# Tiles 2 and 3 take their experts from streamed tables under a gate matrix, in place of gathered rows

## The chip, the cores and the metric

One Trainium2 chip, one of its cores. The metric is device time in microseconds (us) for one execution of the whole program, the median of the timed runs. All data are fp32.

## What is computed

Two layers of a streaming encoder, for 512 prompt tokens and 32 sample tokens with a cache of 256. Each layer adds three things to h:

```
h += W_out [ RMSNorm_h(StickBreaking(q,k,v)) || RMSNorm_g(ChunkMLP(u,v)) ]
h += PEER(RMSNorm(h))                       (product-key single-neuron experts)
h += (p[l] @ W_ple) * sigmoid(RMSNorm(h) @ W_gate + b_gate)
```

The second is what the change touches. Each token has 8 heads; each head picks 16 of 16384 experts by the 16 best sums of two 128-entry score lists, so an expert's number is 128 i1 + i2:

```
q = (xb @ w_q).reshape(t, PEER_HEADS, 2, PEER_DKEY_HALF)
s = jnp.einsum('thpd,hpnd->thpn', q, sub_keys).astype(jnp.float32)
...
g = jax.nn.softmax(sc, axis=-1)
u_sel = jnp.take(u_tab, idx, axis=0)
hid = jnp.einsum('td,thkd->thk', xb, u_sel).astype(jnp.float32)
a = (g * jax.nn.gelu(hid, approximate=False)).astype(xb.dtype)
return jnp.einsum('thk,thkd->td', a, jnp.take(v_tab, idx, axis=0))
```

u_tab and v_tab are 16384 x 1024 per layer, 67 MB each. The outputs are the final norm of h and the new k, v and mlp v rows.

## The kernel before, in words

**Tiles.** The tokens stand in five tiles: 0 to 3 of 128 prompt tokens, and tile 4, the sample's 32 (`SAMPLE`). Group 0 is tiles 0 and 1, group 1 is tiles 2, 3 and 4. Mixers, projections and embedding run per group.

**Order.** One list, `SCHEDULE`, written by `schedule()`, holds all stages in order. Each engine walks through the same list and issues its own part of every stage, with semaphores between engines; so each engine's order is fixed. Stage names that matter here: `squares`/`scale`/`turn` (norm and transposition), `q`, `k`, `v`, `ua`, `va` (projections), `attZ`, `attS`, `attE`, `attP` (attention of one head), `mix*` (chunk MLP), `wout`, `pq` (PEER queries), `score` on PE and `halves`, `sums`, `choice` on DVE (routing of one head of one tile), `ple` and `gate` (embedding), and `peer` (one gather step).

**Experts by gathering.** `ITEMS` lists one entry per layer, tile and head: 8 per prompt tile, 2 for the sample (whose 32 tokens x 8 heads are packed in 128 partitions). A head has 16 steps, one per chosen expert. In step (j, k) POOL issues two indirect DMAs (L789) of 128 rows of 4 KB: the u rows of head j into one of `NU` = 4 buffers, and the v rows of head j-1 into one of `NV` = 5. DVE forms the dot product of each token with its u row (L1162). ACT applies gelu to a head's 16 sums (L1013), DVE multiplies by the gates (L1172). A v row is then added in one of two ways, which `shares()` decides per four rows from the load that the planner puts around them: on PE as a matmul with a diagonal matrix (built by DVE, L1188; matmuls L1433, into the banks `experts`), or on DVE as a scaled addition into h (L1199).

**How work is put beside gathers.** `beside(gathers, work)` spreads a list of other stages evenly over a list of gather steps, by the costs in `LOAD`. In before every stage but the first mixer stands beside gather steps: heads 0 to 3 beside routing, heads 3 to 15 beside the mixers of tile 1 and group 1 and the routing of tiles 1 and 2, then for each group the routing of what is left, the embedding of the other group and the next layer's mixer.

**Weights.** SP loads each weight block of 2 MB (`load_unit`, L681) into one of two slots (`NW` = 2) once the stage that used the slot last is done. Matmuls with weights are `by_token` (L1406, 8 matmuls of 512 columns) and `by_column` (L1416, 8 of 256 or 288 columns). PSUM has eight banks: two for `experts`, five that all other stages take in turn, and `att_out`.

Of the kernel before, what the change touches and what calls it, by code (L numbers as in the profile page):

```python
# [25 lines left out]
U32 = mybir.dt.uint32  # L26
# [4 lines left out]
P = 128  # L31
D = 1024
# [9 lines left out]
W = H * DH  # L42
NKEYS, EXPERTS, TOPK = 128, 128 * 128, 16
# [16 lines left out]
LAGS = {"norm": [1, 1], "k": [1, 2], "va": [1, 3], "wout": [2], "gate": [2]}  # L60
# [170 lines left out]
for l_ in range(L):  # L231
    for g_ in range(2):
        FIRST_ITEM[l_, g_] = len(ITEMS)
        for t_ in GROUPS[g_]:

            ITEMS += [(l_, t_, h_) for h_ in range(2 if t_ == SAMPLE else H)]
ITEM_COUNT = len(ITEMS)
# [29 lines left out]
def beside(gathers, work):  # L267
# [4 lines left out]
    for i, s in enumerate(gathers):  # L272
# [19 lines left out]
        "ple": (2.1, 0), "gate": (7.8, 0), "gateA": (0, 1.5)}  # L292
# [5 lines left out]
LATE = 0.15  # L298
START = 3


def schedule():
# [7 lines left out]
    def behind(item):  # L310
        return (item + 1, ADDED + 1)

    b = [FIRST_ITEM[0, 0], FIRST_ITEM[0, 1], FIRST_ITEM[1, 0], FIRST_ITEM[1, 1], ITEM_COUNT]
# [13 lines left out]
    out += beside(gathers(START, b[1]), attention_stages(0, later, mix_stages(0, later), H + 3)  # L327
                  + output_stages(0, later) + query_stages(0, SECOND_PASS) + routing_stages(0, later)
                  + mixer_stages(0, 1) + routing_stages(0, [2]))
    for k in (1, 2):  # L330
        l = k // 2
        own, other = k % 2, 1 - k % 2
        start, step = behind(b[k])
        late = routing_stages(l, [SAMPLE, 3] if own else [1])
        out += beside(gathers(b[k], start, 0, step), late[:int(len(late) * LATE)])
        out += beside(gathers(start, b[k + 1], step), late[int(len(late) * LATE):]
                      + embedding_stages(0, other) + mixer_stages((k + 1) // 2, other)
                      + routing_stages((k + 1) // 2, [2 if other else 0]))

    start, step = behind(b[3])  # L340
    late = routing_stages(1, [SAMPLE, 3])
    out += beside(gathers(b[3], start, 0, step), late[:int(len(late) * LATE)])
    two, step2 = behind(b[3] + H)
    three, step3 = behind(b[3] + 2 * H)
    end, step4 = behind(ITEM_COUNT)
    out += beside(gathers(start, two, step, step2), late[int(len(late) * LATE):] + embedding_stages(1, 0)
                  + embedding_products(1, 1))
    out += beside(gathers(two, three, step2, step3), embedding_tile(1, 2))
# [21 lines left out]
def bank_uses(s):  # L370
# [7 lines left out]
    if k in ("samZ", "samE"):  # L378
        return [s + (half,) for half in range(2)]
# [1308 lines left out]
```

## Time and profile before

| | us |
|---|---|
| median of 3 timed runs (3724.12 to 3748.42) | 3740.26 |
| span of the profiled execution | 3730.2 |
| PE busy | 2764.3 |
| DVE busy | 2767.5 |
| POOL busy | 2581.7 |
| ACT busy | 863.5 |

The profile is of one execution, apart from the timed runs; the page gives its span from the first to the last instruction, and no separate time for the whole of it. The median of the runs is 10.1 us above that span, which is taken as what lies around it. Engines overlap, so their busy times do not add up to the span. In timelines and groups an fp32 matmul counts as two records of PE (PE are the matmuls, PEld the loads of the stationary operand). PEclk is the granted clock of PE as a share of 2.4 GHz, so 0.50 is 1.2 GHz.

### The profile page before, as it was taken

Reading aid. Unit: us, or ns where it says so; the run is one execution under the profiler, and the core shown is the slowest. Engines: PE = TensorE matmul, PEld = TensorE weight load, DVE = VectorE, ACT = ScalarE, POOL = GpSimd, SP = SyncE. Lnnn points to the kernel's source line nnn. Section 1 sums busy time; section 2 is a strip of 40 time slices with the busy share of each in tenths; the row PEclk is TensorE's granted clock in tenths of the full one; section 3 lists DMA queues with packets and bytes.
Section 4 is the critical chain, followed back from the end, with each engine's and each line's share of the span. In section 5 each row is a group of like instructions: output and inputs, shape, how many; then the busy total and the mean of one; then the engine's idle time right before and its main releaser. Section 6 shows DMA issues by size and latency. Waiting matters only on the chain.

```text
span 3730.2 us, 27568 instructions
## 1 busy us (share of the span) xinstructions
PE 2764.3 (74%) x7340; PEld 1262.9 (34%) x7340; DVE 2767.5 (74%) x6501; ACT 863.5 (23%) x1543; POOL 2581.7 (69%) x2198
## 2 busy tenths in 40 slices
PE   8637768998777777877867779887877776655667
PEld 4413424454322223443422234453422222221222
DVE  0377796687888887677887977888888878766661
ACT  3413212652100003253100142553100012200012
POOL 0066666677678776677777777777787777777772
PEclk9778889998899988988899889988899998877789
DMA  5288998988899999999999999999999999999994
GB/s 196 98 306 315 370 345 332 348 309 324 316 335 334 365 369 403 401 371 366 374 349 364 368 374 390 383 329 362 348 339 349 345 367 365 409 353 353 351 367 137
DMA packets 329970, 1266.53 MB, mean 340 GB/s; under 512 B 37781, under 2 KB 38805, under 8 KB 323161
## 3 DMA queue, kind: packets, MB, share of 16 engines
q0 software_dynamic: 313344, 1140.99, 82.6%
q1 hardware_dynamic: 16472, 123.79, 8.4%
q8 instruction: 61, 1.00, 0.1%
q14 instruction: 93, 0.75, 0.1%
HBM read 1256.96 MB, written 6.82 MB: 339 GB/s over the span
## 4 chain that ended last, share of the span: by engine, by line
POOL 33%; PE 22%; DMA 17%; issue 14%; DVE 11%; ACT 2%; another core or an unknown queue 1%; DVEq 0%; ACTq 0%; SPq 0%; POOLq 0%
POOL urows L789 17%; POOL vrows L789 16%; PE experts L1433 10%; DMA urows<-in_peer_u,idx 9%; DMA vrows<-in_peer_v,idx 7%; PE bank L1406 6%; DVE urows L1162 3%; PE bank L1416 3%; DVE h L1199 1%; DVE diag L1188 1%; DMA vrows<-in_peer_v,idx_sam 1%; DVE work L1072 1%; DVE part L1138 0%; DVE work L1128 0%
## 5 line engine op out<-in xcount | busy, mean ns | idle before, releaser
L1433 PE MATMUL experts<-vrows,diag 128*128 128x512 f32 (+1 forms) x2896 | 1584.8, 687 | 790.3 <-DMA vrows<-in_peer_v,idx 464.4
L1162 DVE CUSTOM_DVE_ANT_0 urows<-urows,xn 128x1024 f32<-128x1024 f32 x1088 | 1325.4, 1221 | 548.9 <-DMA urows<-in_peer_u,idx 470.8
L789 POOL DMA_INDIRECT urows<-in_peer_u,idx x1024 | 1216.3, 1188 | 615.4 <-issue 286.4
L789 POOL DMA_INDIRECT vrows<-in_peer_v,idx x1024 | 1218.2, 1190 | 405.5 <-issue 279.1
L1433 PEld LDWEIGHTS experts<-vrows,diag 128*128 128x128 f32 (+1 forms) x2896 | 561.3, 209 | 1673.7 <-issue 1328.0
L1406 PE MATMUL bank<-weights,xT 128*128 128x512 f32 (+1 forms) x1280 | 575.6, 602 | 4.1 <-ACT xT L849 4.1
L1199 DVE SCALAR_TENSOR_TENSOR h<-vrows,amount,h 128x1024 f32<-128x1024 f32 x364 | 466.3, 1281 | 0.0
L1406 PEld LDWEIGHTS bank<-weights,xT 128*128 128x128 f32 (+1 forms) x1280 | 223.5, 178 | 331.8 <-issue 325.8
L840 ACT ACTIVATE work<-bank 128x256 f32<-128x256 f32 (+3 forms) x100 | 42.2, 424 | 976.7 <-PE bank L1604 464.4
L1416 PE MATMUL bank<-xT,weights 128*128 128x288 f32 (+2 forms) x896 | 197.6, 384 | 14.8 <-ACT xT L849 6.1
L1416 PEld LDWEIGHTS bank<-xT,weights 128*128 128x128 f32 x896 | 163.0, 208 | 52.8 <-issue 8.2
L1188 DVE TENSOR_TENSOR diag<-ident,amount 128x512 f32<-128x512 f32 x256 | 176.3, 689 | 2.2
L1013 ACT ACTIVATE act_hid<-hid 128x16 f32<-128x16 f32 x68 | 14.6, 215 | 470.1 <-DVE hid L1162 402.9
L789 POOL DMA_INDIRECT vrows<-in_peer_v,idx_sam x64 | 71.0, 1109 | 42.3 <-PE experts L1433 29.8
L840 ACT ACTIVATE routing<-bank 128x288 f32<-128x288 f32 (+4 forms) x66 | 25.8, 400 | 294.3 <-PE bank L1416 166.7
L998 ACT ACTIVATE ex<-best,negm 128x16 f32<-128x16 f32 (+1 forms) x80 | 24.2, 303 | 292.4 <-DVE negm L1108 280.1
L1260 DVE SCALAR_TENSOR_TENSOR work<-bank,work 128x128 f32<-128x128 f32 (+3 forms) x64 | 31.1, 485 | 81.9 <-ACT work L947 75.9
L1604 PE MATMUL bank<-weights,routing 64*128 64x128 f32 (+1 forms) x320 | 74.7, 330 | 21.9 <-remote 11.0
L1162 DVE DVE_READ_ACCUMULATOR2_ANT hid<- 128x1 f32 x1088 | 88.2, 81 | 0.0
L849 ACT ACTIVATE xT<-bank,gains 128x128 f32<-128x128 f32 (+1 forms) x240 | 61.9, 363 | 109.2 <-PE bank L1381 94.3
L947 ACT ACT_TABLE_LOAD x66 | 84.7, 1283 | 1.2
L789 POOL DMA_INDIRECT urows<-in_peer_u,idx_sam x64 | 71.0, 1110 | 19.5 <-issue 19.5
(139 smaller groups left out, 2364.1 us busy)
## 6 DMA issues: line engine op xcount, KB each, us to landing
weights<-in_w_in SPq DMA_DIRECT2D x20, 2048.0 KB
weights<-in_w_out SPq DMA_DIRECT2D x10, 2048.0 KB
weights<-in_w_peer_q SPq DMA_DIRECT2D x10, 2048.0 KB
urows<-in_peer_u,idx POOLq DMA_INDIRECT x1024
vrows<-in_peer_v,idx POOLq DMA_INDIRECT x1024
weights<-in_w_ple_gate SPq DMA_DIRECT2D x8, 2048.0 KB
weights<-in_w_ple SPq DMA_DIRECT2D x4, 1024.0 KB
weights<-in_sub_keysT SPq DMA_DIRECT2D x5, 512.0 KB
```

Of the source, the lines that this page charges most:

```text
L789: pool.indirect_dma_start(out=rows[:, where, :], out_offset=None, in_=table, in_offset=bass.IndirectOffsetOnAxis(ap=index, axis=0))\
L840: act.activation(out, banks[BANK[use]][0:rows, 0:cols], func, **kw)\
L849: last = act.activation(out[:, k, :], banks[BANK[use]][:, P * k:P * k + rows], ACT.Copy, scale=gains[:, l, gain, k0 + k:k0 + k + 1])
L947: last = act.activation(x, x, ACT.Ln, bias=1.0)
L1072: mark(dve.match_replace(c, a[:, 0:8], b, BELOW))
L1162: dve.tensor_tensor_reduce(row, row, xn2[:, t, :], 1.0, 0.0, ALU.mult, ALU.add, hid[:, j % 2, k:k + 1]).then_inc(dotted.sem, 1)
L1188: dve.tensor_tensor(diag[:, m % ND, :, 0:ROWS[t]], where[:, :].unsqueeze(1).to_broadcast(full), amount[:, j % 2, QUARTER * q:QUARTER * q + ...
L1199: dve.scalar_tensor_tensor(out=h[:, t, :], in0=vrows[:, n % NV, :], scalar=amount[:, j % 2, k:k + 1], in1=h[:, t, :], op0=ALU.mult, op1=AL ...
L1406: last = pe.matmul(b[0:r, :], xT[:, k, x_cols:x_cols + r], w[:, k, :], start=(k == 0), stop=(stop and k == KD - 1))
L1416: last = pe.matmul(b[:, 0:cols], w[:, k, P * block:P * block + P], xT[:, k, c0:c0 + cols], start=(k == 0), stop=(k == KD - 1))
L1433: last = pe.matmul(experts[c][0:ROWS[t], :], diag[:, (4 * j + q) % ND, k % QUARTER, 0:ROWS[t]], vrows[:, n % NV, 512 * c:512 * c + 512], s ...
L1604: last = pe.matmul(b[0:r, NKEYS * p:NKEYS * p + NKEYS], queries[lo:lo + DH, :], subT[lo:lo + DH, e, :], start=True, stop=True)
```

## The change

Tiles 2 and 3 no longer gather. `ITEMS` keeps tiles 0 and 1 and the sample, 18 heads per layer in place of 34. For tiles 2 and 3 together (256 tokens) every expert is computed:

- Routing of tiles 2 and 3 ends in `sel`: i1, i2 and gate of each token's 128 choices, no index. PE transposes them (`hotT`).
- For half of the i1 values at a time (`CHUNKS` = 2), and 8 tokens per block, DVE writes one-hot rows of i1 times the gate (`hot1`, 8 x 64 columns) and of i2 (`hot2`, 8 x 128 columns), and PE multiplies them for each token into a 128 x 64 block of gates, which ACT copies out (`hot`, `gm`, 32 blocks per half).
- Then for each i1: `U` is 8 matmuls of 256 columns with a 128-expert block of the transposed u table, ACT applies gelu, `mask` multiplies by the gates on DVE, and `V` is 4 matmuls of 512 columns that add into four PSUM banks over all 128 values. `flush` adds these banks to h.
- The tables are streamed by SP in blocks of 512 KB into the two weight slots, cut in eight (`SLOTS`): four for u, four for v. The gate matrix (128 x 16384 values) takes the place of the buffers that the mixers use (`kT`, `v`, `xs`, `mlp` and others), so mixers and this stage exclude each other. A host-side layout `peer_uT` is added.
- The order: heads 3 to 7 stand beside the mixers of tile 1 and group 1 and all their routing; the rest of layer 0 (146 gather steps) beside its dense stage; 14 steps beside layer 0's first embedding and layer 1's first mixer; heads 18 to 25 beside the rest of the routing, the second embedding and mixer; 178 steps beside the second dense stage. The last embeddings and final norms follow after all gathers.

```
+def dense_stages(l):
+    out = []
+    for c in range(CHUNKS):
+        blocks = [(l, c, b) for b in range(BLOCKS)]
+        out += in_turns([("hot",) + x for x in blocks], [("gm",) + x for x in blocks])
+        tiles = [(l, n) for n in range(CHUNK * c, CHUNK * c + CHUNK)]
+        out += in_turns(*([(k,) + x for x in tiles] for k in ("U", "mask", "V")), behind=LAGS["V"])
+    return out + [("flush", l)]
...
+        "hotT": (0.5, 0), "hot": (0, 2.6), "gm": (1.9, 0), "U": (2.2, 0), "mask": (0, 0.5), "V": (1.8, 0),
+        "flush": (0, 2.8)}
...
+    out += beside(gathers(START, MIDDLE[0]), attention_stages(0, later, mix_stages(0, later), H + 3)
                   + output_stages(0, later) + query_stages(0, SECOND_PASS) + routing_stages(0, later)
-                  + mixer_stages(0, 1) + routing_stages(0, [2]))
...
+                  + mixer_stages(0, 1) + routing_stages(0, GROUPS[1]) + turned[0])
+    out += beside(gathers(MIDDLE[0], last, 0, step), dense_stages(0))
...
+    out += beside(gathers(last, nxt, step), embedding_stages(0, 0) + mixer_stages(1, 0) + route[:ready])
+    middle = nxt + MIDDLE[1]
+    out += beside(gathers(nxt, middle), route[ready:] + embedding_stages(0, 1) + mixer_stages(1, 1)
+                  + routing_stages(1, GROUPS[1]) + turned[1])
+    last, step = behind(ITEM_COUNT)
+    out += beside(gathers(middle, last, 0, step), dense_stages(1))
+    out += [("finalparams",)]
+    out += embedding_stages(1, 0) + embedding_stages(1, 1)
...
+            def load_table(l, n, table):
...
+                elif table == "u":
+                    eng.wait_ge(*products_done.after(("U", l, n - DEEP)))
+                else:
+                    eng.wait_ge(*dense_added.after((l, n - DEEP)))
...
+                    mark(dve.tensor_tensor(one, iota[:, CHUNK * c:CHUNK * c + CHUNK].unsqueeze(1).to_broadcast(full),
+                                           hotT[:, 0, at].unsqueeze(2).to_broadcast(full), ALU.is_equal))
+                    dve.tensor_tensor(hot2[:, m % 2, :].rearrange("p (a n) -> p a n", a=BLOCK),
+                                      iota[:, :].unsqueeze(1).to_broadcast([P, BLOCK, P]),
+                                      hotT[:, 1, at].unsqueeze(2).to_broadcast([P, BLOCK, P]), ALU.is_equal)
+                    settle()
+                    dve.tensor_tensor(one, one, hotT[:, 2, at].unsqueeze(2).to_broadcast(full), ALU.mult)\
+                        .then_inc(hots_made.sem, 1)
...
+                    dve.wait_ge(*act_read.after(("U", l, n)))
+                    x = hid_dense[:, m % NA, :]
+                    dve.tensor_tensor(x, x, gates3[:, :, n % CHUNK], ALU.mult).then_inc(masked.sem, 1)
...
+                    for k in range(BLOCK):
+                        last = pe.matmul(out[:, CHUNK * k:CHUNK * k + CHUNK], hot2[:, m % 2, P * k:P * k + P],
+                                         hot1[:, m % 2, CHUNK * k:CHUNK * k + CHUNK], start=True, stop=True)
...
+                    pe.wait_ge(s_in[to], slot_in(l, n))
...
+                    for k in range(KD):
+                        last = pe.matmul(out[:, 0:DCOLS], w[:, k, :], xT[:, k, 0:DCOLS], start=(k == 0),
+                                         stop=(k == KD - 1))
...
+                    pe.wait_ge(*masked.after((l, n)))
+                    pe.wait_ge(s_in[to], slot_in(l, n))
+                    for k in range(len(DENSE)):
+                        for c in range(2):
...
+                            last = pe.matmul(out[:, :], hid_dense[:, m % NA, P * k:P * k + P],
+                                             streams[:, to, 512 * c:512 * c + 512], start=(n == 0), stop=(n == P - 1))
```

On PE, before, in layer 0 where tile 2's experts are added while the sample and tile 3 are routed (`experts` are the banks that gather the v rows, line 1604 are the score matmuls):

```order
L1433 MATMUL experts<-vrows,diag 128x512 x14
L1604 MATMUL bank<-weights,routing 32x128 x2
L1433 MATMUL experts<-vrows,diag 128x512 x12
L1604 MATMUL bank<-weights,routing 32x128 x2
L1433 MATMUL experts<-vrows,diag 128x512 x12
```

In the changed program, layer 0, in the dense stage (line 1818 is U, 1831 is V, 1595 the expert rows of tile 1; `weights` holds the streamed blocks, `routing` the hidden values):

```order
L1818 MATMUL bank<-xT,weights 128x256 x8
L1831 MATMUL bank<-weights,routing 128x512 x4
L1818 MATMUL att_out<-xT,weights 128x256 x8
L1831 MATMUL bank<-weights,routing 128x512 x4
L1818 MATMUL bank<-xT,weights 128x256 x8
L1831 MATMUL bank<-weights,routing 128x512 x4
L1595 MATMUL experts<-vrows,diag 128x512 x2
```

PE's rows of gathered experts, 12 to 14 matmuls between two scores, have given way to 12 matmuls per index, with a gathered row only now and then.

On DVE, in the changed program, at the start of layer 0's dense stage (lines 1462 to 1468 are one block's one-hot rows, 1291 a dot product, 1317 a diagonal matrix):

```order
L1462 TENSOR_TENSOR routing<-iota,hotT 128x512
L1464 TENSOR_TENSOR work<-iota,hotT 128x1024
L1468 TENSOR_TENSOR routing<-routing,hotT 128x512
L1291 ISA urows,hid<-urows,xn 128x1024
L1291 ISA hid 128x1
L1317 TENSOR_TENSOR diag<-ident,amount 128x512
```

About one dot product stands there per one or two blocks; in before the routing's steps stood in that place.

At the end of PE's program, before, the last groups' embedding stood between gathered rows:

```order
L1433 MATMUL experts<-vrows,diag 32x512 x6
L1406 MATMUL bank<-weights,xT 128x512 x4
L1433 MATMUL experts<-vrows,diag 32x512 x8
L1406 MATMUL bank<-weights,xT 128x512 x4
L1629 MATMUL bank<-routing,ones_row 128x512
```

In the changed program it follows the last V:

```order
L1831 MATMUL bank<-weights,routing 128x512 x12
L1779 MATMUL bank<-weights 128x512 x8
L1543 MATMUL bank<-ident,gates 128x128 x16
L1568 MATMUL bank<-weights,xT 128x512 x8
L1791 MATMUL bank<-routing,ones_row 128x512
L1568 MATMUL bank<-weights,xT 128x512 x8
```

No gathered row stands among the products of the last embeddings (lines 1779, 1568 and 1791) any more.

## Rows read from the trace of the kernel before

**Rows 1.** The page: slices of DMA, packets, queue of the gathers

```profile
DMA  5288998988899999999999999999999999999994
DMA packets 329970, 1266.53 MB, mean 340 GB/s; under 512 B 37781, under 2 KB 38805, under 8 KB 323161
...
q0 software_dynamic: 313344, 1140.99, 82.6%
```

**Rows 2.** The page: the chain that ended last, by line

```profile
POOL urows L789 17%; POOL vrows L789 16%; PE experts L1433 10%; DMA urows<-in_peer_u,idx 9%; DMA vrows<-in_peer_v,idx 7%; PE bank L1406 6%; DVE urows L1162 3%; PE bank L1416 3%; DVE h L1199 1%; DVE diag L1188 1%; DMA vrows<-in_peer_v,idx_sam 1%; DVE work L1072 1%; DVE part L1138 0%; DVE work L1128 0%
```

**Rows 3.** The page: groups of instructions; busy us, mean ns, idle before and releaser

```profile
L1433 PE MATMUL experts<-vrows,diag 128*128 128x512 f32 (+1 forms) x2896 | 1584.8, 687 | 790.3 <-DMA vrows<-in_peer_v,idx 464.4
L1162 DVE CUSTOM_DVE_ANT_0 urows<-urows,xn 128x1024 f32<-128x1024 f32 x1088 | 1325.4, 1221 | 548.9 <-DMA urows<-in_peer_u,idx 470.8
...
L1199 DVE SCALAR_TENSOR_TENSOR h<-vrows,amount,h 128x1024 f32<-128x1024 f32 x364 | 466.3, 1281 | 0.0
...
L1188 DVE TENSOR_TENSOR diag<-ident,amount 128x512 f32<-128x512 f32 x256 | 176.3, 689 | 2.2
```

**Rows 4.** Windows: stretch, length, busy us by engine, clock, DMA share, GB/s

```profile
0.00:177.00 177.00, 129.21 (x431) 79.57 (x432) 30.75 (x96) 73.06 (x132) 3.98 (x21) 0.87 0.38 142
177.00:325.00 148.00, 74.15 (x195) 33.69 (x193) 114.95 (x365) 11.90 (x30) 95.02 (x83) 0.78 0.86 314
...
633.00:1035.00 402.00, 347.11 (x1184) 183.45 (x1183) 310.05 (x637) 157.03 (x242) 277.44 (x224) 0.91 0.90 328
...
1086.00:1380.00 294.00, 213.14 (x450) 81.76 (x448) 248.79 (x794) 28.48 (x63) 230.21 (x195) 0.92 0.97 356
```

**Rows 5.** Timeline of PE: start us, length us, line, out<-in, records

```profile
29.69 7.07 PE L1416 MATMUL bank<-xT,weights 128*128 128x256 f32 x32
36.59 7.03 PE L1406 MATMUL bank<-weights,xT 128*128 128x512 f32 x16
...
53.02 20.77 PE L1406 MATMUL bank<-weights,xT 128*128 128x512 f32 x48
...
803.72 1.95 PE L1573 MATMUL bank<-mlp,wsT 128*128 128x64 f32 x16
805.50 3.65 PE L1433 MATMUL experts<-vrows,diag 128*128 128x512 f32 x8
...
814.50 3.67 PE L1573 MATMUL bank<-mlp,wsT 128*128 128x64 f32 x16
```

**Rows 6.** Windows of PE at work without gaps, and with

```profile
20.00:74.00 54.00, 52.62 (x154) 29.96 (x153) 1.38 (x2) 5.39 (x10) 1.09 (x1) 1.00 0.45 164
100.00:150.00 50.00, 31.57 (x97) 19.49 (x96) 14.22 (x36) 27.73 (x50) 0.00 (x0) 0.69 0.25 93
```

**Rows 7.** Groups by form, DVE and ACT

```profile
L1132 DVE TENSOR_TENSOR work<-work,topi 128x256 f32<-128x256 f32 x128 | 48.6, 421 | 1.2
...
L840 ACT ACTIVATE work<-bank 128x256 f32<-128x256 f32 x64 | 24.5, 384 | 696.5 <-PE bank L1604 343.5 <-issue 256.3 <-DVE work L1092 96.7
```

**Rows 8.** Windows for one tile alone: urows, diag (DVE is third), then bank

```profile
1086.00:1380.00 294.00, 119.00 (x98) 115.18 (x97) 0.92 0.97 356
...
1086.00:1380.00 294.00, 201.94 (x394) 75.44 (x392) 16.50 (x24) 0.92 0.97 356
...
325.00:1035.00 710.00, 334.33 (x1266) 199.24 (x1266) 25.91 (x45) 62.30 (x162) 0.88 0.90 331
1380.00:1888.00 508.00, 223.61 (x728) 132.09 (x728) 10.98 (x24) 42.25 (x118) 0.87 0.99 380
1983.00:2596.00 613.00, 296.01 (x965) 146.18 (x966) 20.47 (x34) 54.01 (x141) 0.92 0.97 367
2897.00:3730.20 833.20, 117.90 (x296) 48.74 (x296) 0.00 (x0) 25.48 (x69) 0.84 0.91 339
```

**Rows 9.** DMA issues: KB each, median us to landing

```profile
h<-in_x SPq DMA_DIRECT2D x4, 512.0 KB, 10.4
```

**Rows 10.** The chain in order of time, its longest wait for u rows

```profile
397.30 16.56 DMA urows<-in_peer_u,idx
```

More of the change, by code:

```diff
@@ L234 @@
         for t_ in GROUPS[g_]:
-            ITEMS += [(l_, t_, h_) for h_ in range(2 if t_ == SAMPLE else H)]
+            if t_ not in DENSE:
+                ITEMS += [(l_, t_, h_) for h_ in range(2 if t_ == SAMPLE else H)]
 ITEM_COUNT = len(ITEMS)
+def dense_stages(l):
[6 more added lines that the diff above has]
+    return out + [("flush", l)]
 def items_in_tile(t):
@@ L326, in schedule @@
     out += beside(gathers(1, START), route[two:])
-    out += beside(gathers(START, b[1]), attention_stages(0, later, mix_stages(0, later), H + 3)
+    turned = {l: [("hotT", l, t) for t in DENSE] for l in range(L)}
+    sample = FIRST_ITEM[0, 1]
+    last, step = behind(sample)
+    out += beside(gathers(START, MIDDLE[0]), attention_stages(0, later, mix_stages(0, later), H + 3)
                   + output_stages(0, later) + query_stages(0, SECOND_PASS) + routing_stages(0, later)
-                  + mixer_stages(0, 1) + routing_stages(0, [2]))
@@ L330, in schedule @@
[L330 to L348, printed above, removed]
-    out += beside(gathers(three, end, step3, step4), embedding_tile(1, 3))
@@ L375, in bank_uses @@
     if k in ("q", "k", "kt", "v", "ua", "va", "attZ", "attT", "mix", "mixT", "wout", "pq", "score", "ple",
-             "gate"):
+             "gate", "hotT", "gm", "U"):
         return [s]
+    if k == "V" and s[2] == 0:
+        return [("acc", s[1], n) for n in range(4)]
     if k in ("samZ", "samE"):
@@ L438 @@
 UNIT_NUMBER = {u: n for n, u in enumerate(UNITS)}
+AFTER_DENSE = {}
+for l_ in range(L):
+    after_ = SCHEDULE[SCHEDULE.index(("flush", l_)):]
+    AFTER_DENSE[l_] = UNIT_NUMBER[next(weight_unit(s) for s in after_ if weight_unit(s) is not None)]
 NORMS = [s[1:] for s in SCHEDULE if s[0] == "squares"]
@@ L597, in encoder @@
         packed = sem("packed")
+        s_in = [sem(f"s_in{n}") for n in range(SLOTS)]
         u_in = [sem(f"u_in{n}") for n in range(NU)]
@@ L752, in _ @@
                 if u is not None and LAST_STAGE[u] == s and UNIT_NUMBER[u] + NW < len(UNITS):
-                    load_unit(UNIT_NUMBER[u] + NW)
+                    n = UNIT_NUMBER[u] + NW
+                    if n in DELAYED:
+                        for k in range(2):
+                            for table in "uv":
+                                load_table(DELAYED[n], 2 * (n - AFTER_DENSE[DELAYED[n]]) + k, table)
+                    else:
+                        load_unit(n)
             for n in range(2):
@@ L1145, in choose @@
                     settle()
[L1146 removed]
+                    dve.tensor_tensor(idx[0:r, row, at], part[0:r, 0, :], part[0:r, 1, :], ALU.add)\
                         .then_inc(routed.sem, 1)
@@ L1229, in _ @@
                             dve.wait_ge(final_in, 16)
-                        out = xn2[0:r, t, :] if what == "ffn" else xs[0:r, n % 2, :]
+                        out = xn2[0:r, ROW_OF[t], :] if what == "ffn" and t not in DENSE else xs[0:r, n % 2, :]
                         dve.scalar_tensor_tensor(out=out, in0=h[0:r, t, :], scalar=scale, in1=g_row[0:r, :],
@@ L1445, in _ @@
                     pe.wait_ge(*normed.after(s[1:]))
-                    src = xn2[0:r, t, :] if what == "ffn" else xs[0:r, NORM_NUMBER[s[1:]] % 2, :]
+                    src = xn2[0:r, ROW_OF[t], :] if what == "ffn" and t not in DENSE else xs[0:r, NORM_NUMBER[s[1:]] % 2, :]
                     for half in range(2):
```

231 lines of the change are left out of this document (188 added, 43 removed).

## The prediction

> **What bounds the kernel now.** I read the page's head first, to see which resource is full. The DMA engines are: nine tenths or more in nearly every slice, 340 GB/s over the span, and 1140.99 of 1266.53 MB go through the queue of the gathers (q0) [rows 1]. PE and DVE are each busy for 74%, so neither is full, but neither has much to give. The chain of waits comes second: its largest parts are the two gather lines on POOL (17% and 16%), and behind them what waits for rows to land [rows 2]. The groups say who waits: the expert matmuls were held 464.4 us by v rows, the dot products 470.8 us by u rows [rows 3]. Last I cut the span into stages. Where only gathers and routing run, a head of 16 gather steps takes 49 us (294 us for six, 1086 to 1380) at a DMA share of 0.97; beside the mixers (633 to 1035) it is 57 us at 0.90 [rows 4]. So in before, time is 68 heads of about 50 us, plus 177 us ahead of them and some 65 us behind.
>
> **What the change removes.** Of 34 heads per layer it keeps 18: tiles 0 and 1 and the sample's two. 1024 of 2176 gathers go, at 0.524 MB each 537 MB, and with them 512 dot products of 1.22 us, 128 diag builds of 0.69 us and 512 row additions. If nothing came in, that would be 32 heads x 50 us = 1600 us.
>
> **What it adds, per layer.** The clock decides the price on PE, so I take rows at the full 2.4 GHz. An fp32 matmul stands as two records (a projection of 8 matmuls shows x16). Forty-eight records of 128x512 in a row take 20.77 us: 0.43 us each, 0.86 us a matmul. Thirty-two of 128x256 lie between 29.69 and 36.59 us: 0.216 and 0.43 us. Sixteen of 128x64 lie between 803.72 and 805.50 us: 0.111 each, and the same line needs twice that where the clock is at 1.2 GHz (814.50) [rows 5]. In the stretch 20 to 74 us PE works for 52.6 of 54 us with the granted clock at 1.00, so back-to-back products hold it [rows 6].
> - U: 8 matmuls of 256 columns, 3.45 us. V: 4 of 512, 3.43 us. Together 6.9 us, 128 times: 881 us of PE.
> - gm: 64 blocks of 8 matmuls of 64 columns, 1.78 us each: 114 us of PE.
> - hot: on DVE two operations of 512 columns (0.69 us, as the diag build [rows 3]) and one of 1024. No row has that comparison with 1024 columns; the dot product and the scaled addition of that length bound it, 1.22 and 1.28 us [rows 3], or 1.38 us as twice the 512. I take 1.25. Neighbours on DVE start some 0.08 us before the last one's stated end, so a block is 2.4 to 2.6 us; with 2.5 it is 160 us.
> - mask: 256 columns on DVE, 0.42 us as the routing's 256-column product [rows 7], 54 us in all. It reads the gates with a step of 64 elements, which no row shows. At three times the price it would be 1.3 us per index, and DVE has 6.9; nothing comes of it.
> - ACT empties the banks: 128 x 0.38 us for 256 columns [rows 7], and 64 x 0.77 at most for 512, twice that: under 100 us beside 881. Hidden.
> - Streams: 256 loads of 0.524 MB, 134 MB. Hidden, if they land in time; see the rivals.
>
> **Stage by stage.** Engines work in program order, and the new order separates the stages: the dense stage starts only when the last head is routed and the mixers' buffers are free. So I sum stages, and in each take the engine that has most.
> - A, up to head 3: the same instructions, 325 us [rows 4].
> - B, heads 3 to 7 beside the mixers of tiles 1 to 4 and now the routing of tile 3 and the sample too. Before, 13 heads, up to 1086 us, covered this work less those 16 heads of routing; now 5 do, and DMA needs only 112 MB, 310 us. PE: 334 us on banks in 325 to 1035 [rows 8], some 17 us of attention sums and, in the mixer part, 17 rows at 1.72 us: 380 us; 20 us more where tile 1's routing holds DVE. Then 24 heads are routed beside 32 gather steps. A head costs DVE 8 us: in 1086 to 1380 it is busy for 248.8 us, of which 119.0 on u rows and 16.5 on diag, and about 14 heads' worth of routing steps stand there [rows 4, 8]. So 24 x 8 + 32 x 1.4 = 237 us. Together 637; as some of it overlaps, 620.
> - C, 146 gather steps beside the dense stage of layer 0. PE: 881 + 114, and the rows that the planner leaves it, counted in the changed program, 64 x 1.72 = 110: 1105 us. DMA 153 + 134 MB, at 360 GB/s 800 us: no longer the bound. In the gm stretches DVE has more than PE (160 + 45 steps x 1.4 = 223 against some 195), 27 us over. With filling and draining 1145 us.
> - D, 14 gather steps beside layer 0's embedding and layer 1's mixer of tiles 0 and 1. In before 10 heads covered it (1380 to 1888). Now there is nothing to gather until a head is routed. PE: 224 us on banks there [rows 8], 20 on attention, 24 on rows: 268 us. Such work ran without gathers in 0 to 177 us, where PE was busy for 129: 1.37 times [rows 4]. That gives 367, full overlap 268; I take 310, nearer the middle, as two tiles give the engines more to overlap than the one tile's attention there.
> - E, 128 gather steps beside 38 heads of routing and tiles 2 to 4's embedding and mixer. DVE: 38 x 8 = 304, PE in the mixer part 296 on banks in 1983 to 2596 [rows 8] and some 65 on attention and rows. By parts: 14 heads 145, mixers 360, 24 heads 262; 767, with some overlap 750 us.
> - F, 178 steps beside the dense stage of layer 1: 881 + 114 + 113 rows x 1.72 = 1190, and as in C 15 for the overhang and filling (fewer steps fall beside gm): 1205 us.
> - G, embedding and final norm of all five tiles. In before most of it lay beside gathers: 118 us on banks from 2897 on [rows 8], a few of them scores. Now all of it comes last: 112 x 1.37 and the last store, 160 us.
> Sum: 325 + 620 + 1145 + 310 + 750 + 1205 + 160 = 4515 us. The page's own span is 3730.2 us; the timed runs have their median at 3740.3, 10 us above it, which I add: 4525, given as 4520 us.
>
> **Why it does not pay.** The dense stages cost PE 995 us per layer, more than the 800 us that 16 heads of gathers cost, and only 10 of the 18 remaining heads lie beside them. What the gathers used to hide, the mixers, routing and embedding, now costs its own time.
>
> **Rivals.**
> - *PE never waits* (the other side). If every stage's DVE, ACT and DMA work hid behind PE, the span would be PE's sum: 203 us (A) + 434 (B) + 1105 + 268 + 457 (E) + 1190 + 118 = 3775 us at the clocks of before, some 3600 if the parts that ran at 0.83 to 0.92 ran at full clock; in the middle 3690, with the 10 us 3700, 1% under the median. The sums of B and E hold all their rows on PE here (48 and 84). The case decides from the point where PE's waits over the whole span, at full clock, stay under 130 us. For it: PE's busy share in 633 to 1035 is 86% [rows 4]. Against it: the order; PE reaches its dense products behind the last head's routing, which is DVE's work.
> - *Dense products at a faster pace.* The planner's table gives U 2.2 and V 1.8 us, 4.0 us an index instead of 6.9: 512 us per layer in place of 881. C and F then meet DMA (800 and 860 us): 815 + 880 instead of 1145 + 1205, 3870 us, still slower. Against it: 48 records in a row took 20.77 us, 0.43 us each [rows 5]. (The Trainium skill, "TensorE: Matmul & The Clock Gate", section "Back-to-back issue gap", states a sustained 131 ns for a matmul of 512 columns where its plain formula gives 216; by that rule an index would take 4.2 us, and the same 3870 would come out. The rows have two records of 0.43 us per matmul, four times 215 ns, and no such gain: the trace goes against it.)
> - *The clock falls in the gm stretches*, where PE waits for DVE. Rows and gm at 1.2 GHz take some 390 us per layer against 223: +340 us, 4860. For it: 0.69 in 100 to 150 us, where PE is busy for 63%. Against it: 0.91 in 633 to 1035 at 86% [rows 4, 6].
> - *The streams come late.* Each table has four slots, so a load may take 4 x 6.9 = 27 us before PE waits. At 35 us an index takes 8.8 us: +480 us, 5000. For it: a single wait of 16.6 us for u rows stands in the chain [rows 10]. Against it: half a megabyte landed in 10.4 us even in the crowd at the start [rows 9].
>
> **How the numbers follow.** My forecast 0.82, the clock 0.08, late streams 0.04, the faster pace 0.03, PE never waiting 0.02; 0.01 is for anything else. The range takes in overlap I did not grant (B and E 60 us less each, D and G at their PE sums, 42 and 48 less: 4305) and stalls of 5% on top of 4515 (4740): 4300 to 4740. About 1% is what a measurement can tell from no change. From these cases: faster 0.015, same 0.015, slower 0.97.
>
> **What would show it.** Right: granted clock near 1.00 and PE over 95% busy while U and V run, 6.9 to 7.1 us per index; DMA share there about 0.7; DVE full in the routing stretches; almost no DMA in D and G. Wrong: U or V waiting for DMA; an index under 6 us; D under 250 us; or mixers and dense products of one layer overlapping.

## The result, and the profile after

The changed kernel takes 4805.9 us, median of 4 runs (4803.8 to 4812.2), against 3740.6 of before, measured beside it: 1.2857 times, 95% interval 1.282 to 1.2894. The forecast was slower at 4520 us, range 4300 to 4740. The direction was right; the time lies 66 us above the range. The profiled execution spans 4802.0 us, where the sum of the stages had 4515: 287 us are to be found.

The page of the changed kernel, its head (busy us and share), slices, queues and chain, beside [rows 1, 2]:

```profile
PE 4000.3 (83%) x14008; PEld 2409.4 (50%) x14008; DVE 2368.0 (49%) x5765; ACT 931.0 (19%) x1827; POOL 1347.0 (28%) x1174
...
PE   8475798437999999999986489855699999999997
...
DVE  1476444899433383332126834579963337632112
...
PEclk9686898768999989999987799877889999999998
DMA  4485444345777767776424656555778787787531
...
q0 software_dynamic: 165888, 604.05, 37.4%
q1 hardware_dynamic: 90200, 392.26, 22.5%
...
PE 66%; DVE 22%; issue 5%; ACT 4%; DMA 1%; POOL 1%; DVEq 0%; ACTq 0%; SPq 0%
```

DMA has fallen from nine tenths in nearly every slice to about six, and to 1% of the chain. In the stages outside the dense ones PE and DVE mostly take turns: where DVE shows 8 or 9 from 840 to 1080 us, from 2640 to 2760 and from 3240 to 3480, PE shows 3 to 6. In the gm stretches of the dense stages (from 1680 us, for one) PE shows 9 and DVE 7 or 8. The same by stage, with the columns of [rows 4]:

```profile
0.00:325.00 325.00, 204.34 (x624) 114.00 (x624) 145.08 (x460) 84.91 (x162) 97.05 (x104) 0.83 0.59 220
325.00:440.00 115.00, 86.58 (x340) 61.90 (x340) 51.27 (x126) 50.06 (x87) 33.06 (x28) 0.68 0.55 188
440.00:515.00 75.00, 22.66 (x41) 9.51 (x42) 71.38 (x286) 14.94 (x33) 18.07 (x18) 0.59 0.47 154
515.00:851.00 336.00, 300.71 (x1119) 173.42 (x1120) 118.91 (x216) 152.54 (x247) 75.63 (x59) 0.90 0.42 144
851.00:1100.00 249.00, 93.44 (x227) 38.32 (x225) 232.58 (x954) 23.29 (x81) 61.03 (x63) 0.67 0.44 146
1100.00:1218.00 118.00, 105.65 (x589) 81.36 (x590) 107.07 (x151) 18.71 (x33) 56.83 (x45) 0.86 0.63 202
1218.00:1673.00 455.00, 455.00 (x1565) 298.93 (x1565) 147.62 (x216) 24.95 (x67) 116.37 (x100) 1.00 0.73 260
1673.00:1796.00 123.00, 112.93 (x611) 85.02 (x610) 112.48 (x155) 19.59 (x34) 60.26 (x46) 0.89 0.66 216
1796.00:2262.00 466.00, 465.47 (x1594) 301.72 (x1593) 148.50 (x220) 24.96 (x68) 116.03 (x100) 1.00 0.71 251
2262.00:2560.00 298.00, 257.77 (x805) 144.07 (x804) 61.02 (x141) 130.46 (x235) 19.84 (x21) 0.87 0.35 126
2560.00:2740.00 180.00, 83.02 (x192) 27.90 (x192) 169.95 (x678) 24.85 (x68) 60.93 (x61) 0.73 0.57 193
2740.00:3150.00 410.00, 365.64 (x1277) 196.62 (x1278) 188.12 (x328) 182.51 (x307) 149.96 (x112) 0.91 0.58 200
3150.00:3417.00 267.00, 125.88 (x285) 51.48 (x283) 254.40 (x993) 26.20 (x84) 93.01 (x94) 0.71 0.60 198
3417.00:4646.00 1229.00, 1207.21 (x4492) 779.24 (x4492) 527.88 (x773) 88.29 (x202) 388.97 (x327) 0.97 0.72 248
4646.00:4802.00 156.00, 113.99 (x261) 45.92 (x260) 31.74 (x74) 64.75 (x122) 0.00 (x0) 0.83 0.22 81
```

A is the first row, B the next four (mixer of tile 1, its routing, mixers of group 1, routing of 24 heads), C the four of the dense stage (gm, U and V, twice), D one, E three (routing of 16 heads, embedding and mixers, routing of 24), F and G one each. Against the forecast:

| section | forecast | measured | off |
|---|---|---|---|
| A | 325 | 325 | 0 |
| B | 620 | 775 | +155 |
| C, dense stage of layer 0 | 1145 | 1162 | +17 |
| D | 310 | 298 | -12 |
| E | 750 | 857 | +107 |
| F, dense stage of layer 1 | 1205 | 1229 | +24 |
| G | 160 | 156 | -4 |

So the new work cost nearly what was worked out for it, and 262 of the 287 us lie in B and E, in old work that the gathers no longer cover. The two prices of the sum for which no row stood came out near: the comparison of 1024 columns takes 1.21 us (1.25 taken), the mask 0.60 us (between the 0.42 and 1.3 given). PE's busy time, 4000.3 us, is more than the whole of before: at these clocks hiding every wait behind PE would not have been enough. An index of the dense stage, PE's timeline (start us, length us, records):

```profile
1301.01 3.62 PE L1818 MATMUL bank<-xT,weights 128*128 128x256 f32 x16
1304.47 3.60 PE L1831 MATMUL bank<-weights,routing 128*128 128x512 f32 x8
1307.90 0.38 PE L1818 MATMUL att_out<-xT,weights 128*128 128x256 f32 x1
```

From one U to the next are 6.89 us (1301.01 to 1307.90); the forecast had 6.9.

### The profile page after: what moved, and what is told of

It is laid out like the page before. It is cut to its first block, busy times and chain, and to the rows that moved or that the text cites. A ratio compares the mean times of both kernels' runs of the same rounds, so it can differ in the third digit from the quotient of the medians.

```text
span 4802.0 us, 40288 instructions
## 1 busy us (share of the span) xinstructions
PE 4000.3 (83%) x14008; PEld 2409.4 (50%) x14008; DVE 2368.0 (49%) x5765; ACT 931.0 (19%) x1827; POOL 1347.0 (28%) x1174
## 4 chain that ended last, share of the span: by engine, by line
PE 66%; DVE 22%; issue 5%; ACT 4%; DMA 1%; POOL 1%; DVEq 0%; ACTq 0%; SPq 0%
PE bank L1831 18%; PE bank L1568 12%; PE bank L1818 9%; PE att_out L1818 9%; PE experts L1595 6%; DVE urows L1291 4%; PE bank L1578 4%; DVE work L1193 1%; DVE routing L1468 1%; DVE routing L1462 1%; DVE work L1249 1%; DVE work L1253 1%; DVE work L1464 1%; PE att_out L1805 1%; DVE topi L1192 1%
## 5 line engine op out<-in xcount | busy, mean ns | idle before, releaser
L885 POOL DMA_INDIRECT urows<-in_peer_u,idx x512 | 650.2, 1270 | 2246.1 <-DVE hid L1291 1946.7
L1595 PE MATMUL experts<-vrows,diag 128*128 128x512 f32 (+1 forms) x1360 | 734.5, 675 | 451.5 <-DVE diag L1317 422.6
L1831 PE MATMUL bank<-weights,routing 128*128 128x512 f32 x2048 | 920.6, 593 | 0.0
L1291 DVE CUSTOM_DVE_ANT_0 urows<-urows,xn 128x1024 f32<-128x1024 f32 x576 | 699.3, 1215 | 31.0 <-DMA urows<-in_peer_u,idx 31.0
L885 POOL DMA_INDIRECT vrows<-in_peer_v,idx x512 | 551.1, 1076 | 304.9 <-issue 126.9
L1831 PEld LDWEIGHTS bank<-weights,routing 128*128 128x128 f32 x2048 | 388.7, 190 | 398.3 <-issue 375.3
L1818 PE MATMUL bank<-xT,weights 128*128 128x256 f32 x2048 | 466.8, 381 | 0.0
L1818 PE MATMUL att_out<-xT,weights 128*128 128x256 f32 x2048 | 464.0, 380 | 0.0
L1818 PEld LDWEIGHTS bank<-xT,weights 128*128 128x128 f32 x2048 | 390.4, 191 | 110.3 <-issue 63.4
L1818 PEld LDWEIGHTS att_out<-xT,weights 128*128 128x128 f32 x2048 | 388.6, 190 | 109.1 <-issue 62.9
L1578 PEld LDWEIGHTS bank<-xT,weights 128*128 128x128 f32 x896 | 167.2, 214 | 50.3 <-ACT xT L948 6.6
```

What stands on the lines that cost most here:

```text
L885: pool.indirect_dma_start(out=rows[:, where, :], out_offset=None, in_=table, in_offset=bass.IndirectOffsetOnAxis(ap=index, axis=0))\
L1291: dve.tensor_tensor_reduce(row, row, xn2[:, ROW_OF[t], :], 1.0, 0.0, ALU.mult, ALU.add, hid[:, j % 2, k:k + 1]).then_inc(dotted.sem, 1)
L1578: last = pe.matmul(b[:, 0:cols], w[:, k, P * block:P * block + P], xT[:, k, c0:c0 + cols], start=(k == 0), stop=(k == KD - 1))
L1595: last = pe.matmul(experts[c][0:ROWS[t], :], diag[:, (4 * j + q) % ND, k % QUARTER, 0:ROWS[t]], vrows[:, n % NV, 512 * c:512 * c + 512], s ...
L1818: last = pe.matmul(out[:, 0:DCOLS], w[:, k, :], xT[:, k, 0:DCOLS], start=(k == 0), stop=(k == KD - 1))
L1831: last = pe.matmul(out[:, :], hid_dense[:, m % NA, P * k:P * k + P], streams[:, to, 512 * c:512 * c + 512], start=(n == 0), stop=(n == P - 1))
```

## The experiments

Eleven kernels ran. The times of before beside them were 3737 to 3740 us. A ratio to before stands with its interval where a kernel was timed four times; the other times are of one run each.

**nodense: what does leaving the heads out bring by itself?**

```
-BLOCKS = DCOLS // BLOCK
+BLOCKS = 2
+IDX = 8
...
-        tiles = [(l, n) for n in range(CHUNK * c, CHUNK * c + CHUNK)]
+        tiles = [(l, n) for n in range(PER * c, PER * c + PER)]
...
```

> Left out: 120 of the 128 i1 values of each dense stage (U, mask, V and their table loads) and 60 of its 64 blocks of hot and gm, and the mask of the 8 that stay but for 16 tokens; routing, mixers and the gathers of 18 heads per layer stay. Theory (what the gathers used to cover now stands alone): the changed kernel's span less its two dense stretches (1158 and 1245 us) is 2400 us; in their place come 146 and 178 gather steps bare at 3.06 us (49 us for 16), 447 and 545, and some 10 us for the 8 values: 3400 us, so that leaving 32 heads out of the kernel before brings only some 340 us. Rival (each head that goes brings its 50 us, and the dense stages alone eat it up): 3740 - 32 x 50 = 2140 us.

Measured: 3349.1 us. The two stretches that held the dense stages, and the one between them:

```profile
1120.00:1501.00 381.00, 238.78 (x523) 108.87 (x522) 264.48 (x385) 7.03 (x20) 296.49 (x261) 0.81 0.98 373
1501.00:2707.00 1206.00, 861.92 (x2600) 430.31 (x2601) 702.55 (x2182) 364.42 (x693) 361.17 (x318) 0.82 0.55 186
2707.00:3176.00 469.00, 302.80 (x633) 125.82 (x631) 295.32 (x439) 7.28 (x22) 354.25 (x310) 0.80 0.97 360
```

The first and the last take 381 and 469 us at a DMA share of 0.98 and 0.97. POOL issues 261 and 310 gathers in them, two per step, so a step takes 2.92 and 3.03 us, near the 3.06 of before; the stretches are shorter than the 447 and 545 expected, as the other steps fall ahead or behind, and the rest of the span is longer, 2497 us. So 32 heads out of 68 go and the time falls by 390 us, not by the 1600 that their 50 us each would make. The dense stages then add 1457 us to this kernel. The rival falls. What nodense shows holds for the order of the change, which it keeps: 571 of the 1152 gathers that are left stand in those two stretches, with hardly any other work, while the stages between them run at a DMA share of 0.55. PE is busy in it for 2248.0 of 3347.3 us. How much of the 1600 us a kernel without the dense stages would gain if its gathers were spread over all stages again, as in before, was not tried.

**halfV: does PE set the time of an index?**

```
                     for k in range(len(DENSE)):
                         for c in range(2):
+                            if k and 0 < n < P - 1:
+                                continue
```

> Left out: the two V products of tile 3 for i1 1 to 126 of the index pair within each layer (so 2 x 126 x 2 matmuls of 512 columns). Theory (PE sets the time of an index, 6.9 us of products): 504 matmuls x 0.86 us = 433 us less, 4370 us, an index at 5.2 us with PE still over 95% busy. Rival (streams, gelu or mask set it, or nearly do): less than 250 us go, over 4550, with PE below 90% in the stretches of U and V.

Measured: 4388.6 us, 417 less, with 504 products fewer; 433 were expected. A stretch of U and V:

```profile
1219.00:1571.00 352.00, 352.00 (x1325) 253.10 (x1325) 147.67 (x216) 25.00 (x67) 116.37 (x100) 0.99 0.92 334
```

455 us have become 352 and PE is still busy in all of them, though the DMA share is now 0.92. PE sets the time.

**light: streams and mask made cheaper.**

```
-                eng.dma_start(streams[:, to, :], src).then_inc(s_in[to], 16)
+                eng.dma_start(streams[:, to, 0:512], src[:, 0:512]).then_inc(s_in[to], 16)
...
-                    dve.tensor_tensor(x, x, gates3[:, :, n % CHUNK], ALU.mult).then_inc(masked.sem, 1)
+                    dve.tensor_tensor(x, x, gates[:, DCOLS * (n % CHUNK):DCOLS * (n % CHUNK) + DCOLS], ALU.mult).then_inc(masked.sem, 1)
```

> Left out: the second half of every table block (each load brings 512 of 1024 columns, so 67 MB of streams instead of 134 per layer), and mask reads 256 values that lie side by side instead of every 64th, other ones than it should. Theory (PE sets the time of an index): the mask falls from 0.60 to some 0.42 us and the DMA share beside U and V from 0.72 to about 0.5, and the time stays within 15 us of 4806. Rival (streams or the strided read hold back U or V): over 60 us less.

Measured: 4806.3 us, no change. The mask's group in the changed kernel, and then in this one:

```profile
L1475 DVE TENSOR_TENSOR routing<-routing,gates 128x256 f32<-128x256 f32 x256 | 154.0, 601 | 1304.2 <-ACT routing L939 1304.2
```

```profile
L1475 DVE TENSOR_TENSOR routing<-routing,gates 128x256 f32<-128x256 f32 x256 | 108.8, 425 | 1348.4 <-ACT routing L939 1348.4
```

Each mask is 0.18 us shorter, and DVE waits for ACT by so much more. Beside U and V PE is busy throughout as before, while the DMA share has fallen from 0.73 to 0.57 (about 0.5 was expected):

```profile
1220.00:1676.00 456.00, 456.00 (x1568) 299.42 (x1568) 136.61 (x216) 25.49 (x68) 116.35 (x100) 0.99 0.57 189
```

The late streams are out too.

**apart: the gather steps away from the routing.**

```
...
+    some = gathers(START, MIDDLE[0])
+    out += beside(some[:20], attention_stages(0, later, mix_stages(0, later), H + 3)
+                  + output_stages(0, later) + query_stages(0, SECOND_PASS)) + routing_stages(0, later)
+    out += beside(some[20:], mixer_stages(0, 1)) + routing_stages(0, GROUPS[1]) + turned[0]
...
+    some = gathers(nxt, middle)
+    out += beside(some[:20], route[ready:]) + beside(some[20:], embedding_stages(0, 1) + mixer_stages(1, 1))
+    out += routing_stages(1, GROUPS[1]) + turned[1]
```

> The gather steps that stand beside routing in the middle of layers 0 and 1 are moved beside the mixers (of 80 and 128 steps, all but 20 in the routing of layer 1's tiles 0 and 1). Theory (routing is DVE's work alone and the dot products of the gathers stand in its way; the mixers have DVE free for 60% and PE for 10%): routing of 24 heads falls from 240 and 257 us to some 195 to 200, tile 1's from 75 to 65; the mixers take the rows, some 10 to 25 us more in each layer; together 60 to 120 us less, 4710 us. Rival (PE is what the mixers are full of): what routing gives the mixers take back, within 30 us of 4806. Rival (the mixers wait for DVE's dot products already): slower by over 50 us.

Measured: 4761.3 us, ratio 1.2738 (1.2708 to 1.2767), 45 less. Tile 1's mixer and its routing, mixers of group 1 and routing of 24 heads in layer 0; mixers and routing in layer 1:

```profile
325.00:454.00 129.00, 96.06 (x380) 62.85 (x380) 73.14 (x176) 52.94 (x90) 53.01 (x48) 0.78 0.78 272
454.00:530.00 76.00, 14.07 (x47) 9.57 (x48) 64.63 (x266) 21.72 (x60) 11.45 (x7) 0.55 0.09 30
530.00:867.00 337.00, 314.61 (x1134) 175.07 (x1132) 166.01 (x278) 145.69 (x221) 132.44 (x114) 0.92 0.67 229
867.00:1075.00 208.00, 29.96 (x101) 15.56 (x100) 194.20 (x885) 18.71 (x77) 1.61 (x2) 0.51 0.06 21
2720.00:3167.00 447.00, 401.70 (x1373) 209.28 (x1374) 283.71 (x465) 189.16 (x315) 277.04 (x209) 0.93 0.83 300
3167.00:3376.00 209.00, 30.84 (x104) 16.05 (x103) 194.06 (x885) 19.00 (x77) 1.51 (x2) 0.51 0.06 21
```

Routing falls from 249 and 267 us to 208 and 209, DVE busy for 194 of them: 24 heads at 8.1 us. Tile 1's routing stays at 76. In layer 0 the mixers of group 1 take their steps for nothing (336 to 337 us) and tile 1's mixer gives back 14 (115 to 129); in layer 1 the mixers give back 37 (410 to 447). The theory holds in kind, and gives less than its 60 to 120.

**costs: the planner told what U and V cost.**

```
-        "hotT": (0.5, 0), "hot": (0, 2.6), "gm": (1.9, 0), "U": (2.2, 0), "mask": (0, 0.5), "V": (1.8, 0),
+        "hotT": (0.5, 0), "hot": (0, 2.6), "gm": (1.9, 0), "U": (3.5, 0), "mask": (0, 0.6), "V": (3.5, 0),
```

> The planner's table gets U and V at 3.5 us each (2.2 and 1.8 before) and mask at 0.6. The steps beside gm fall from 98 to 78 of 324 and the rows on PE from 340 to 329. Theory (DVE is full beside gm, PE beside U and V, and a row costs PE 1.72 us): 20 dot products of 1.3 us and 11 rows of 1.72 us less where they bind, 25 to 45 us less, 4770 us. Rival (the dense stages are set by what the planner doesn't touch): within 10 us of 4806.

Measured: 4791.2 us, ratio 1.2822 (1.2793 to 1.285), 15 less: between the two, and no more than a trifle of the 1065 us lost. Its interval overlaps that of the change, though its four times (4789.9 to 4794.8) lie below the change's four: so small a gain is near the noise.

**mid46: hardly a gather step beside the mixers** (on top of costs).

```
-MIDDLE = [8, 8]
+MIDDLE = [4, 6]
```

> With the costs of the run costs (4791 us), and 16 gather steps in place of 80 beside layer 0's mixers and routing, 96 in place of 128 in layer 1; the dense stages take the others. It is for the mixers: does PE wait there for what the gathers bring, or for the mixers' own steps? Theory (own steps: norms, heads' sums, exponents between products): the mixers of group 1 in layer 0 stay at 320 us or more with PE idle for 25 us or more. Rival (dot products and rows on DVE and PE): they fall under 310 us with PE idle for under 12. The time as a whole: routing some 35 us less in layer 0, the dense stage some 45 us more, 4790 us.

Measured: 4763.3 us, 27 less than expected. The mixers of group 1 in layer 0, and the largest of PE's waits there (us in total, times, longest):

```profile
505.00:819.00 314.00, 287.52 (x1094) 164.53 (x1093) 65.16 (x139) 146.10 (x236) 13.41 (x12) 0.92 0.21 73
```

```profile
PE att_out L1662 <- ACT work L1079: 6.6, 6, 2.0
PE bank L1543 <- DVE gates L1363: 5.9, 2, 4.1
PE bank L1543 <- DVE gates L1183: 5.1, 2, 2.7
PE bank L1543 <- DVE xn L1360: 5.0, 1, 5.0
```

336 us become 314 and PE's idle time goes from 35 to 26 us. The length lies between the two expectations, the idle time is the theory's. What remains are the mixers' own steps, attention's exponents on ACT and norms on DVE. In layer 1, with 83 gathers beside the mixers in place of 112, they take 414 us (410 in the change), and PE's idle time is 46 us (44).

**hots_alone and hots_wide: what sets the gm stretches?** First, no gathers beside hot and gm:

```
+def hots_alone(some, work):
+    half, out = len(some) // 2, []
+    for c, mine in enumerate((some[:half], some[half:])):
+        out += [s for s in work if s[0] in ("hot", "gm") and s[2] == c]
+        out += beside(mine, [s for s in work if s[0] in ("U", "mask", "V") and s[2] // CHUNK == c])
+    return out + work[-1:]
...
-    out += beside(gathers(MIDDLE[0], last, 0, step), dense_stages(0))
+    out += hots_alone(gathers(MIDDLE[0], last, 0, step), dense_stages(0))
...
```

> No gather steps stand beside hot and gm; all 324 stand beside U and V. Theory (in the four stretches of gm, 115 to 133 us, DVE is the bound, with hot and the dot products): each falls to the price of 32 blocks of hot, 83 to 90 us, together some 125 us less; beside U and V 35 more rows are on PE, 60 us more; 65 us less, 4740 us. Rival (PE, busy for nine tenths there, is as much the bound): the rows and products keep their time wherever they stand, within 20 us of 4806.

Measured: 4835.8 us, ratio 1.2932 (1.2877 to 1.2986), 30 more: both theories fall. Two gm stretches, and PE and DVE in one (timeline):

```profile
1105.00:1214.00 109.00, 109.00 (x513) 109.00 (x512) 75.98 (x95) 18.57 (x31) 1.88 (x2) 0.50 0.03 7
1695.00:1801.00 106.00, 105.27 (x510) 105.13 (x509) 75.10 (x93) 18.57 (x31) 2.27 (x2) 0.52 0.02 6
```

```profile
1152.55 3.62 PE L1813 MATMUL bank<-routing,work 128*128 128x64 f32 x16
...
1152.80 0.69 DVE L1470 TENSOR_TENSOR routing<-iota,hotT 128x512 f32<-128x512 f32 x1 [0.99 <-PE att_out L1813]
...
1155.97 3.62 PE L1813 MATMUL att_out<-routing,work 128*128 128x64 f32 x16
```

DVE, free of dot products, now waits for PE. PE has no gap (109.00 of 109) and a block takes 3.42 us (1152.55 to 1155.97), since the clock stands at 0.50: nearly twice the 1.78 us of the forecast. From the first gm product to the last the four stretches take 109, 107, 109 and 105 us for 117, 109, 121 and 121 before, 38 less in all; those of U and V lose 67 to the steps moved there. So the same products were put back to back with one of 512 columns in each block:

```
                     out = take(s)
+                    pe.matmul(out[:, :], hot2[:, m % 2, 0:P], hot1[:, m % 2, :], start=True, stop=True)
                     for k in range(BLOCK):
```

> The order of hots_alone (4836 us), and ahead of the 8 products of each gm block one product of 512 columns into the same bank, which the 8 then write over: 128 products more, the result as before. In hots_alone PE is busy for 109 of 109 us of a gm stretch, its records of 64 columns all at 0.213 us, the granted clock 0.50. Theory (with 512-column products between them, as the expert rows were in the changed kernel, the clock comes up): a block falls from 3.41 us to the 2.65 us that hot costs on DVE, or to 16 x 0.112 + 0.86 = 2.65 on PE, a stretch from 109 to some 88 us, four times 21 us, 4755 us. Rival (the clock in these stretches does not depend on what the products are): a block grows by 1.7 us at 1.2 GHz, a stretch to 164 us, 5050 us.

Measured: 4750.2 us, ratio 1.2704 (1.2679 to 1.2729): 128 products more, and 86 us less than hots_alone. The same two stretches and a block:

```profile
1103.00:1189.00 86.00, 86.00 (x575) 70.93 (x575) 74.09 (x93) 18.70 (x32) 1.42 (x2) 0.99 0.02 5
1668.00:1753.00 85.00, 85.00 (x575) 69.91 (x573) 75.24 (x93) 18.51 (x31) 1.23 (x1) 1.00 0.02 7
```

```profile
1153.69 1.08 PE L1812 MATMUL att_out<-routing,work 128*128 128x512 f32 x2
...
1154.61 1.89 PE L1814 MATMUL att_out<-routing,work 128*128 128x64 f32 x16
```

The clock is at 0.99 and 1.00 (0.96 and 1.00 in layer 1), and 109 and 106 us have become 86 and 85. The theory holds to 5 us.

**all_three, all_wide and apart_11: the orders together.** all_three is apart, costs and hots_alone with `MIDDLE = [11, 8]`; all_wide adds the wide product to it; apart_11 is apart and costs with `MIDDLE = [11, 8]`.

> The order of apart and of hots_alone and the costs of costs together, and three more heads beside layer 0's mixers (heads 3 to 10). If the gains add: 45 us (apart) and what hots_alone gives, 65 us, and some 15 us from the steps that leave layer 0's dense stage: 4680 us. If the dense stages' products are the bound whatever the order (256 indices x 6.9 us = 1766, gm and rows besides), no order of these stages comes below 4600, and the kernel before (3740) stays far ahead.

> The run all_three (4795 us) with the same added product of 512 columns in each gm block. Theory (the clock in the gm stretches comes up): four times 20 us less, 4715 us. Rival (it stays at 0.50): 5010 us.

> The order of apart and the costs of costs, with heads 3 to 10 instead of 3 to 7 beside layer 0's mixers, and gathers beside gm as in the change. Theory (the gains of apart, 45 us, and of costs, 15 us, add; 48 steps leave the dense stage, of which 16 rows x 1.72 = 28 us and 12 dot products beside gm; the mixers give back some 20): 4730 us. Rival (fewer rows in the gm stretches let the clock fall there, as in hots_alone): 4770 us or more.

Measured: all_three 4795.4 us (ratio 1.2822, 1.2768 to 1.2876), all_wide 4715.6 (1.2612, 1.2583 to 1.2642), apart_11 4761.7 (1.2735, 1.271 to 1.276). all_three missed its 4680 by 115 us: the slow clock of hots_alone came with it (0.50 to 0.54 in its four gm stretches), and all_wide, with the clock up (0.94 to 1.00), takes 80 of them back; the rest was not followed. all_wide met its 4715. apart_11 missed its 4730 by 32 us and stays under its rival's 4770: its gm stretches of layer 0, with fewer rows between the products, take 111 and 106 us at a clock of 0.73 and 0.72, and layer 0's mixers are 33 us longer than in apart, where 20 were expected; that these two make the 32 us is argued. The fastest of these kernels, all_wide, is 90 us faster than the change, and 978 us slower than before. No run here came below before with the whole work done.

## Why the prediction was right in sign and too low

- **Dense stages (C, F): right, shown.** 6.89 us an index, PE busy in 455 of 455 us at a clock of 1.00, DMA share 0.71 to 0.73, as listed under what would show it. halfV shows that PE sets the time. PE's busy time is 34 us over in C (1139 for 1105) and 17 in F (1207 for 1190); its waits and the filling are 23 and 22 us, where 40 and 15 were granted. So the two sections' 41 us too many are the balance of errors in both directions.
- **Why it is slower: right in kind, shown by nodense.** The last sentence of that argument in the prediction was that what the gathers hid now costs its own time; 32 heads make 1600 us by their own price, and 390 when they are left out in the order of the change. How much of the difference is that order, and how much the work itself, no run separates.
- **B, the step that failed: "in each take the engine that has most".** For the mixers that was PE, 380 us of rows and 20 for tile 1's routing. PE's bank rows were right, 342 us (334 taken from [rows 8]); attention and expert rows took more than the sum had, which priced a row at the full clock where 0.59 to 0.90 was granted, and PE is busy for 410 us. But from 325 to 851 us are 526: it is idle for 116, of which 28 in tile 1's mixer, 52 in tile 1's routing and 35 in the mixers of group 1. These stages, whose engines wait for each other in turn, are longer than the sum of their busiest engine. Tile 1's routing is a stage of DVE, busy there for 71 of 75 us, and by the prediction's own 8 us a head its eight heads make 64, not 20; PE's two waits there (50.2 us in total, times, longest):

```profile
PE experts L1595 <- DVE diag L1317: 50.2, 2, 34.3
```

  That gathers can fill such waits at no cost is shown by apart for the mixers of group 1 in layer 0 (336 and 337 us, PE idle for 35 and then 22); that the 13 heads of before did so for all of this work is argued. The 155 us: 30 of PE's busy time, 96 of idle time beyond the 20, 12 of routing (249 for 237), and 17 that I took off for an overlap that isn't there.
- **E, the same step.** Mixers 410 us for 360, PE idle for 44 of them, its busy time right (366). The first routing 180 for 145: all 16 heads stand there, where I counted 14, and 29 dot products, where I counted 24. Routing of 24 heads right (267 for 262). Again 17 us of overlap not there. Sum 107. So of the 262 us of B and E 140 are PE's idle time, 36 its busy time, 52 routing and 34 overlap that I granted and that isn't there.
- **The yardstick was at hand.** For G I took the ratio 1.37 of [rows 4], for D a pick between it and 1 (310 / 268 = 1.16), and came within 4 and 12 us; that D's pick was so near is in part luck. Measured over PE's busy time, the mixers are 336 / 300.7 = 1.12 and 410 / 365.6 = 1.12, tile 1's alone 115 / 86.6 = 1.33, D 298 / 257.8 = 1.16. D's 1.16 on the mixers of B and E (380 and 360 us) would have added some 116 us, and their idle time is 28 + 35 + 44 = 107 of the 262; tile 1's routing, a stage of DVE's own, had to be added beside it. The full 1.37 would have been too much.
- **What the idle time is made of** is shown for the mixers of group 1 in layer 0 only: mid46 takes most gather steps away, and 26 of 35 us stay. That routing and mixers can't overlap more because both use `work` is read from the code and was not tried.
- **Rivals.** Late streams: out (light). PE never waiting: out, it waits 802 us (4802.0 less 4000.3), and its busy time alone is 225 us above the 3775 of that rival. A faster pace of the products: out (6.89 us). The clock in the gm stretches: it stood at 0.86 to 0.89 and the stretches came out as forecast; but hots_alone shows what the rival had right. With PE's waits and gathered rows between the products the clock stood at 0.86, with neither at 0.50, and with one wide product in place of the rows at 1.00. The prediction's "back-to-back products hold it", read from one stretch [rows 6], does not hold for these narrow products.
- **Signs.** DMA was not almost gone in D and G: its share is 0.35 and 0.22 there.
- **The range** allowed stalls of 5% on 4515 us; they were 6.4%. An error of one kind, waits of old work, ran in one direction through B and E, and the upper end did not hold it: the ratio 1.37 on the mixers of both (380 and 360 us) would have been 274 us more.

## What to carry to other kernels

When a transfer that bounded a kernel is taken out, what it hid need not run at the busiest engine's sum. Look in the trace for such a stage without cover, take its ratio of length to busy time as the upper end for the uncovered stages (1.37 here, where 1.12 to 1.33 came out), and add up stages whose engines take turns. The gain of leaving out the bound is not the price of what was left out (390 us for 1600 here): the stages that stood beside it stay, and an order that runs them one after another adds them up. A stage of many narrow products can be limited by the clock; one wide product more per block may shorten it, and it costs one run to see.

## What the runs showed of the hardware

- **Being busy did not hold the clock.** In hots_alone PE's 128x64 products follow each other without a gap, 109.00 us of 109, and the granted clock is 0.50, that is 1.2 GHz. The loads of the stationary operand (PEld) fill the stretch as well, 109.00 of 109, and a record of 64 columns takes as long there as its load (0.23 and 0.22 us), so PE's busy time may not be the products' alone; beside U and V at 1.00 the loads are busy for 298.93 of 455 us. The second such stretch began at 1.00, behind U and V; after 32 records and a wait of 0.73 us for DVE the clock was at 0.50, and it stayed there to the end of the stretch, though PE waited no more:

```profile
1694.60 1.89 PE L1813 MATMUL bank<-routing,work 128*128 128x64 f32 x16
1696.33 1.95 PE L1813 MATMUL att_out<-routing,work 128*128 128x64 f32 x16
1699.02 3.36 PE L1813 MATMUL bank<-routing,work 128*128 128x64 f32 x16 [0.73 <-DVE routing L1476]
...
1710.00:1801.00 91.00, 91.00 (x429) 91.00 (x428) 64.73 (x80) 15.57 (x26) 2.27 (x2) 0.50 0.01 1
```

  With one 128x512 product per block it is 0.99 and 1.00 (2.4 GHz) in layer 0, with gathered rows between the blocks 0.86 to 0.89, with fewer of them 0.72 and 0.73 (apart_11). The Trainium skill, "TensorE: Matmul & The Clock Gate", section "Part 1: The HAM clock gate", says that throttled is the default and that activity releases it. If PE's busy time in the trace is read as that activity, a stretch without gaps would run at the full clock; here it did not.
- **The mask's strided read costs DVE 1.41 times here.** With one of its two operands read at a step of 64 elements a product of 256 values takes 601 ns (the changed kernel), side by side 425 (light). The Trainium skill, "SBUF — State Buffer", section "Door 1: The DMA port swizzle", says that accesses within one 16-byte line have full bandwidth and each new line is paid for; the trace agrees, with the price of 0.18 us for 256 reads.
